# Two opening groups on all tokens, one item sequence, and a transposed input in a two-layer fp32 decoder trunk

**Profiler page.** The page is one execution under the profiler, slowest core; times in us unless marked ns, Lnnn a source line. Parts: engine busy times, 40 slices in busy tenths (PEclk is TensorE's granted clock), DMA queues, the critical chain, the costliest instruction groups (busy, mean ns, idle before and its releaser), DMA issues.

```text
span 1607.0 us, 21031 instructions
## 1 busy us (share of the span) xinstructions
PE 1565.7 (97%) x7295; PEld 1294.4 (81%) x7295; DVE 1233.3 (77%) x1167; ACT 1062.8 (66%) x1109; POOL 88.0 (5%) x93
## 2 busy tenths in 40 slices
PE   8999999999999998999999999999999999999996
PEld 6888888888888877887887887887887887887884
DVE  5664765444665587988888888888888888888886
ACT  5566553444557646777777777777777777777774
POOL 0000000000000005920000000000000000002000
PEclk9999999999999999999999999999999999999998
DMA  9753455454543354999999999999999999999991
GB/s 367 243 180 131 157 208 184 183 184 182 184 183 132 123 186 158 374 404 394 374 386 355 374 385 356 372 388 357 386 392 357 373 391 357 373 384 366 415 370 74
DMA packets 74202, 471.68 MB, mean 294 GB/s; under 512 B 9088, under 2 KB 14976, under 8 KB 19248
## 3 DMA queue, kind: packets, MB, share of 16 engines
q1 hardware_dynamic: 71648, 462.01, 75.5%
q0 software_dynamic: 2512, 9.12, 1.4%
HBM read 458.52 MB, written 12.58 MB: 293 GB/s over the span
## 4 chain that ended last, share of the span: by engine, by line
PE 92%; DVE 3%; ACT 2%; issue 2%; DMA 0%; DVEq 0%; SPq 0%; ACTq 0%
PE bank L502 29%; PE bank L504 28%; PE bank L503 28%; PE bank L711 2%; ACT w_hi L896 1%; PE bank L582 1%; PE bank L604 1%; PE bank L532 1%; PE bank L592 1%; DVE w_lo L1220 1%; DVE gates L1325 0%; PE bank L552 0%; PE bank L566 0%; DVE xg_lo L1529 0%; DVE xs L1333 0%
## 5 line engine op out<-in xcount | busy, mean ns | idle before, releaser
L1220 DVE TENSOR_TENSOR w_lo<-raw_ring,w_hi 128x2048 fp32r<-128x2048 f32 x429 | 982.8, 2293 | 225.2 <-ACT w_hi L896 210.2
L896 ACT CAST w_hi<-raw_ring 128x2048 fp32r<-128x2048 f32 x429 | 820.6, 1913 | 133.9 <-PE bank L504 131.1
L502 PE MATMUL bank<-w_hi,xg_hi 128*128 128x512 f32 x896 | 360.7, 403 | 1.3 <-DVE xg_lo L1529 1.3
L504 PE MATMUL bank<-w_hi,xg_lo 128*128 128x512 f32 x896 | 351.0, 392 | 0.0
L503 PE MATMUL bank<-w_lo,xg_hi 128*128 128x512 f32 x896 | 349.2, 390 | 0.0
L502 PE MATMUL bank<-w_hi,t_hi 128*128 128x512 f32 x656 | 263.6, 402 | 3.3 <-DVE t_lo L1248 1.9
L503 PE MATMUL bank<-w_lo,t_hi 128*128 128x512 f32 x656 | 256.0, 390 | 0.0
L504 PE MATMUL bank<-w_hi,t_lo 128*128 128x512 f32 x656 | 256.0, 390 | 0.0
L502 PE MATMUL bank<-w_hi,aT_hi 128*128 128x512 f32 x536 | 210.9, 394 | 13.0 <-DVE aT_lo L1406 13.0
L503 PE MATMUL bank<-w_lo,aT_hi 128*128 128x512 f32 x536 | 209.7, 391 | 0.0
L504 PE MATMUL bank<-w_hi,aT_lo 128*128 128x512 f32 x536 | 209.6, 391 | 0.0
(11 more groups left out here) (190 smaller groups left out, 894.4 us busy)
## 6 DMA issues: line engine op xcount, KB each, us to landing
raw_ring<-in_w_moe SPq DMA_DIRECT2D x336, 1024.0 KB, 6.0
raw_ring<-in_w_dense SPq DMA_DIRECT2D x93, 1024.0 KB, 4.8
h_rows<-kT SPq DMA_DIRECT2D x22, 256.0 KB, 5.8
gates<-h_rows SPq DMA_DIRECT2D x7, 512.0 KB, 5.7
y_rows<-gates POOLq DMA_DIRECT2D x7, 512.0 KB, 6.5
xs<-in_x SPq DMA_DIRECT2D x2, 512.0 KB, 6.0
out<-work SPq DMA_DIRECT2D x4, 256.0 KB, 2.5
qT<-in_gain_ffn POOLq DMA_DIRECT2D x1, 512.0 KB, 5.6
```

The costliest lines, as they stand in the source:

```text
L502: pe.matmul(to, l_hi, r_hi, start=first, stop=False)
L504: return pe.matmul(to, l_lo, r_hi, start=False, stop=last)
L896: act.copy(w_hi[:, u % SPLIT, :], raw_ring[:, u % RAW, :]).then_inc(s_hi, 1)
L1220: dve.tensor_tensor(w_lo[:, s, :], raw_ring[:, u % RAW, :], w_hi[:, s, :].bitcast(F32), ALU.subtract).then_inc(s_lo, 1)
```

**Old kernel.**

- time, median of 3 runs: 1613.17 us (1608.96 to 1613.25)
- the profiled execution, its own time: 1608.87 us
- its span: 1607.0 us
- TensorE matmul (PE) busy: 1565.7 us, 97%
- VectorE (DVE), ScalarE (ACT) busy: 1233.3 us, 1062.8 us
- mean granted TensorE clock: 0.995
- bytes moved by DMA: 471.68 MB

**Computes.**

```python
T, D_MODEL, D_FF_DENSE, N_EXPERTS, TOP_K, D_FF_EXPERT = 256, 1024, 2816, 8, 2, 3584
for layer in range(2):
    h = rms_norm(x, norm_mix[layer])
    proj = h @ w_in[layer]                      # q, k, v of three branches, and gates
    y_a, y_b, y_c = sliding_window(...) @ w_br_a, moba(...) @ w_br_b, dilated(...) @ w_br_c
    x = x + (gates[0] * y_a + gates[1] * y_b + gates[2] * y_c) @ w_out[layer]
    h = rms_norm(x, norm_ffn[layer])
    x = x + (swiglu(h, ...) if layer == 0 else moe_swiglu(h, ...))
return rms_norm(x, norm_final)

def moe_swiglu(h, w_router, w_gate, w_up, w_down):
    top_val, top_idx = lax.top_k(h @ w_router, TOP_K)
    combine = sum(one_hot(top_idx) * softmax(top_val))
    for e in range(N_EXPERTS):
        out = out + combine[..., e:e + 1] * ((silu(h @ w_gate[e]) * (h @ w_up[e])) @ w_down[e])
```

**Modification.** The host passes x a second time, transposed (`x_T`), and the first two units are rounded and split in four pieces each. After the second mixer, the first two groups of expert 0 are computed for all 256 tokens while the router works; their activations are then gathered by fp32 matmuls with the selection matrix. All rows of all items, those of item 0 too, go through memory: VectorE computes where each goes, ahead of the weights of the choice, and the rows of an item are transposed before the down product of the group before its last. The last down product of an item is interleaved with the first group of the next in the order of every other group. The rows that come back from memory are added to the stream inside the last item's loop.

```diff
-WARM_START, WARM_HALF, WARM_CHOICE, WARM_RANK = 12, 6, 14, 5
+WARM_START, WARM_HALF, WARM_CHOICE, WARM_RANK = 18, 6, 14, 5
 SyncE (queue of loads)
-            load_x(0)
-            sp.dma_start(ident[:], c_ident).then_inc(s_ident, 16)
             sp.dma_start(gain_col[:], gains_T).then_inc(s_gain0, 16)
+            load_xT(0)
+            fill_tiles(0)
+            load_xT(1)
+            fill_tiles(1)
...
+            for at in range(2 + 2 * RAW):
+                if at == ROWS_AT:          # ROWS_AT = 10
+                    load_rows(0)
+                step(0, at, 0, at)
...
 GpSimd
-            pool.wait_ge(s_hth, 1)
-            link(pool.tensor_scalar(h_tok[:, 0, :], h_tok[:, 0, :], rstd[:, 0:1], None, ALU.mult))
-            pool.tensor_tensor(htok_lo[:, 0, :], h_tok[:, 0, :], htok_hi[:, 0, :].bitcast(F32), ALU.subtract).then_inc(s_htl, 1)
...
+            pool.wait_ge(s_blank, 16 * (ITEMS * P // ZERO_ROWS))
+            pool.wait_ge(s_hnorm, TB)
+            pool.wait_ge(s_dest, 1)
+            for c in range(2):
+                for t in range(TB):
+                    pool.indirect_dma_start(out=h_rows, out_offset=bass.IndirectOffsetOnAxis(ap=row_to[:, c, t:t + 1], axis=0),
+                                            in_=h_tok[:, t, :], in_offset=None).then_inc(s_sent, 16)
...
 TensorE, square()
-                pe.wait_ge(s_lo, u + 1)
+                if u > 1:
+                    pe.wait_ge(s_lo, u + 1)
                 for t, to in enumerate(banks):
                     for k in range(4):
+                        if u < 2 and t == 0:
+                            if k % 2 == 0:
+                                pe.wait_ge(s_trl, 2 * u + k // 2 + 1)
+                            pe.wait_ge(*((s_tile_lo, 3 * u + k + 1) if k < 3 else (s_lo, u + 1)))
...
 TensorE, mixer()
-                if l == 0:
-                    transpose_stream(0, 0)
-                pe.wait_ge(s_trl, 16 * l + 2)
-                if l == 0:
-                    keep_warm(WARM_START, bank[7], t_hi[:, 0:2, :].rearrange("p k t -> p (k t)"))
+                if l:
+                    pe.wait_ge(s_trl, 16 * l + 2)
+                else:
+                    pe.wait_ge(s_clear, 2)
+                    keep_warm(WARM_START, bank[7], w_lo[:, SPLIT - 1, 0:COL]).then_inc(s_warm, 1)
...
 TensorE, behind mixer(1)
-            keep_warm(WARM_HALF, bank[4], warm)
-            transpose_stream(3, 1)
...
-            keep_warm(WARM_CHOICE, bank[6], warm)
...
-            keep_warm(WARM_RANK, bank[6], warm)
-            pe.wait_ge(s_htl, TB)
...
+            def gather_act(par, ready):
+
+                pe.wait_ge(s_pick, 1)
+                pe.wait_ge(s_act, ready)
+                for f in range(2):
+                    for t in range(TB):
+                        last = pe.matmul(bank[par][:, f * P:(f + 1) * P], act_tok[:, par, t, f * P:(f + 1) * P],
+                                         pick[:, t, :].bitcast(F32), start=t == 0, stop=t == TB - 1)
+                last.then_inc(s_at, 1)
...
+            def further_groups(i, sent=False, done=0):
...
+                gate_up(MOE_U0 + TAIL + 1, 1, 1, 1, xg_hi, xg_lo, moe_unit(i, TAIL + 2))
+                if sent:
+                    turn_rows(i + 1)
+                down(MOE_U0 + TAIL + 2, 0, 1, acc1, ff0(i) + (g + 1), moe_unit(i, TAIL + 3), False, False)
+
+            def next_group(i):
+
+                u = ITEM_UNITS - 1
+                pe.wait_ge(s_gal, i * 2 + 3)
+                gate_up(MOE_U0 + u, 0, 0, 1, xg_hi, xg_lo, moe_unit(i, u + 1))
+                pe.wait_ge(s_gal, i * 2 + 4)
+                act_transpose(1, 1, ff0(i + 1))
+                gate_up(MOE_U0 + u + 1, 1, 0, 1, xg_hi, xg_lo, moe_unit(i, u + 2))
+                down(MOE_U0 + u + 2, 1, 1, acc1, ff0(i + 1), moe_unit(i, u + 3), False, True)
...
-            gather(0)
-            first_group(0, 0)
-            with pe.Fori(0, SENT) as i:
-                middle(i, sent=True)
-                act_transpose(1, 1, ff0(i + 1))
-                turn_rows(i + 1)
-                last_down(i)
-                first_group(i + 1, ITEM_UNITS)
-                pe.wait_ge(s_yrow, i * 2 + 2)
...
+            pe.wait_ge(s_trl, 4 * 7 + 2)
+            square(MOE_U0, 0, [bank[0], bank[1]], lambda t, k: transpose_stream(3, 1) if (t, k) == (0, 3) else None)
+            logits()
+            square(MOE_U0 + 1, 1, [bank[0], bank[1]], lambda t, k: turn_logits() if (t, k) == (0, 2) else None)
+            square(MOE_U0 + 2, 0, [bank[6], bank[7]], lambda t, k: ranks() if (t, k) == (0, 1) else None)
+            gather_act(0, ff0(0) + 1)
+            square(MOE_U0 + 3, 1, [bank[6], bank[7]])
+            turn_rows(0)
+            down(MOE_U0 + 4, 0, 1, acc1, ff0(0) + 1, MOE_U0 + 5, True, False)
+            pe.wait_ge(s_gal, 1)
+            gate_up(MOE_U0 + 5, 0, 0, 1, xg_hi, xg_lo, MOE_U0 + 6)
+            gather_act(1, ff0(0) + 2)
+            pe.wait_ge(s_gal, 2)
+            gate_up(MOE_U0 + 6, 1, 0, 1, xg_hi, xg_lo, MOE_U0 + 7)
+            down(MOE_U0 + 7, 1, 1, acc1, ff0(0) + 2, MOE_U0 + 8, False, False)
+            group(MOE_U0 + 8, MOE_U0 + 8, 1, 1, acc1, xg_hi, xg_lo, ff0(0) + 3, 1, False)
+            further_groups(0, True, 1)
+            next_group(0)
+            with pe.Fori(1, SENT) as i:
+                second_group(i, i * 2 + 2)
+                further_groups(i, True)
+                next_group(i)
...
 ScalarE
             def round_output(i):
-                act.wait_ge(s_used, moe_unit(i, ITEM_UNITS))
                 for ch in range(2):
+                    act.wait_ge(*((s_used, moe_unit(i, ITEM_UNITS)) if ch else (s_half, i + 1)))
...
 VectorE, behind the ranks
+            dve.wait_ge(s_count, 1)
+            link(dve.tensor_scalar(r_over, bank[2][:, 0:E], float(P), None, ALU.is_gt))
+            link(dve.tensor_tensor_scan(r_cum, c_ones[:, 0:E], r_over, 0.0, ALU.mult, ALU.add))
+            link(dve.scalar_tensor_tensor(out=r_shift, in0=r_cum, scalar=float(P), in1=c_spare, op0=ALU.mult, op1=ALU.add))
+            dve.tensor_tensor(r_dest, r_rank, over(c_row, TB), ALU.add)
...
+            dve.tensor_copy(row_to[:], r_to).then_inc(s_dest, 1)
...
 VectorE, the last item
             weigh_picked(SENT)
-            middle(SENT)
-            dve.wait_ge(s_back, 16 * 2 * TB)
-            for c in range(2):
-                for t in range(TB):
-                    last = dve.scalar_tensor_tensor(out=xs[:, t, :], in0=r_row[2 * c + t], scalar=r_back_w[:, c, t:t + 1],
-                                                    in1=xs[:, t, :], op0=ALU.mult, op1=ALU.add)
-                link(last)
-            split_act(1, 1, ff0(N_EXP))
-            split_output(N_EXP - 1)
-            add_output(N_EXP - 1)
...
+            middle(SENT, fetched=True)      # calls add_row(c, t) behind each of its last four pairs of groups
+            split_act(1, 1, ff0(N_EXP))
+            split_output(SENT)
+            add_output(SENT)
```

More of the change, by code:

```diff
@@ L224, in bass_trunk @@
         s_x = [sem(f"s_x{ch}") for ch in range(2)]
+        s_xT = [sem(f"s_xT{half}") for half in range(2)]
+        s_tile = [sem(f"s_tile{k}") for k in range(2 * 3)]
+        s_tile_hi = sem("s_tile_hi")
+        s_tile_lo = sem("s_tile_lo")
+        s_clear = sem("s_clear")
+        s_warm = sem("s_warm")
         s_ident = sem("s_ident")
@@ L355, in fill @@
                 sp.dma_start(raw_ring[:, slot, :], src).then_inc(s_raw[slot], 16)
-            for u in range(MOE_U0):
+            for u in range(2, MOE_U0):
+                if u == 3:
+                    load_x(0)
+                    load_x(1)
                 if u == 4:
+                    sp.dma_start(ident[:], c_ident).then_inc(s_ident, 16)
                     for to, src in ((rope[:], c_rope), (mask[:], c_masks),
@@ L370, in _, with step, turns_from, over_to_next @@
                     sp.dma_start(h_rows[r:r + ZERO_ROWS, :].rearrange("p (s t) -> p s t", s=4), zeros).then_inc(s_blank, 16)
-                if u == 0:
-                    load_x(1)
             def load_rows(i):
                 sp.wait_ge(s_sent, 16 * 2 * TB)
-                sp.wait_ge(s_ga, i * 2)
+                if not isinstance(i, int) or i:
+                    sp.wait_ge(s_ga, i * 2)
                 sp.dma_start(x_row, h_rows[bass.ds(i * P, P), :]).then_inc(s_xrow, 16)
[L380 to L395, removed]
+            def step(i, at, e, unit):
+                fill(MOE_U0 + at, moe_unit(i, at - RAW + 1), w_moe[e, unit])
+            def turns_from(i, first, done=0):
+                with sp.Fori(done, ITEM_UNITS // RAW - 1) as turn:
+                    for q in range(first, first + RAW):
+                        fill(MOE_U0 + q, turn * RAW + moe_unit(i, q - RAW + 1), w_moe[i, turn * RAW + q])
+            def over_to_next(i):
+                load_rows(i + 1)
+                for at in range(TAIL, TAIL + 3):
+                    step(i, at, i, at)
+                for at in range(2):
```

(135 more changed lines are left out.)

359 lines of the change are left out of this document (188 added, 171 removed).

**Estimate beforehand.** TensorE was taken as the bound, its matmuls covering 97% of the span. 1613.2 - 6.5 (start) + 3 (routing) - 11 (items) - 6.5 (end) = 1592 us, range 1583 to 1603.

**Outcome.** The kernel now needs 0.92% less time.

The changed kernel takes 1596.35 us (median of 4 runs, 1595.64 to 1597.57) against 1611.14 us (4 runs, 1608.96 to 1613.25): ratio 0.9908, 95% interval 0.9892 to 0.9925, 14.8 us less. The two profiled executions lie 12.6 us apart in their spans. That of the kernel before is one of its quicker ones: its other executions are up to 6 us longer, at a granted clock of 0.992 to 0.995, which is why medians and spans differ a little. Beside the later runs the kernel before took 1613.21 us (median of 10); against that figure the gain is 16.9 us.

What follows compares the result with a forecast made beforehand.

Steps and rivals of the forecast that it cites:

- Start: Before the first weight matmul: x already transposed, unit split in quarters, warming ends at about 8.5 us; 6.5 us saved.
- Item boundaries: At seven boundaries, rows transposed ahead of a down product hide TensorE's waits for aT_lo and xg_lo: 11 us saved.
- Routing: Between the mixer's last weight matmul and expert 0: work nearly even, plus a 5 us stall for token rows; 3 us lost.
- nearly even: In routing: 11 us of warming and gather dropped, against 10.9 us of matmuls, 3 of fp32 gathers, 1 of transposed rows.
- slower case: Scatter and read land at loaded times, TensorE stalls some 15 us, clock drops, boundaries keep waits: about 1615 us; slower 0.03.
- landing times: In routing, token rows go to memory and back: four scattered writes 10.7 us to landing, one read 8.4 us.
- End: After the last item: additions moved into the loop save 3.4 us wait, 2.5 slow clock; output halves 0.5: 6.5 us.

Runs made afterwards that it cites:

- rows at hand: Changed kernel with item 0's rows read at once from input x, two places earlier in the load queue, not the scattered rows: 1588.61 us, ratio 0.9855.

**Why the prediction was right in the whole and wrong in two of its sizes and one of its reasons.**

The forecast was 1592 us, from 1583 to 1603, against 1613.2 us before: 21 us of gain. The changed kernel took 1596.35 us: 14.8 us less than the 1611.14 us of the kernel before beside it. The main cause of the gain is the order at the seven item boundaries. With that order alone put back the kernel took 1605.82 us and not 1596.35, the waits of TensorE for the remainders aT_lo (1.19 us) and xg_lo (0.19 us) came back at each boundary, and the item period went from 119.26 to 120.7 us.

**Start: forecast 6.5 us, measured 5.9.** It said that the warming matmuls would end at 8.5 us and the weights follow at once. They ended at about 7.9 us, and the first weight matmul started at 7.97 us, not at 14.41. That lead is 6.4 us. It grew by 0.8 where the eight transposes no longer stand, and waits of 0.38 and 0.35 us for the next pieces of weights, with slower first matmuls behind them, took 1.2; with smaller shifts in the mixers 5.9 us are left at their end.

**Item boundaries: forecast 11 us, measured 10.9.** It said that transposing the rows ahead of a down product would hide both waits. Both waits went, and the size is right, but the reason given fits only the shorter one, for xg_lo. The row transposes stood between the transposes of the last activation and the product that waits for aT_lo, so moving them away alone would have uncovered more of that wait. What covers it is the other part of the change: twelve matmuls of the next item's weights now stand there (2.97 us from the transposes to the product at one boundary, aT_lo ready after 2.05). The two parts were undone together only, so the share of each is not measured. A new order on ScalarE and VectorE alone does not help: with ScalarE and VectorE alone told to treat the activation first, in the kernel before, the wait for aT_lo vanished and the kernel took 24 us more (1637.01 us). The weight roundings then stood behind transposes that had not been reached.

**Routing: forecast 3 us lost, measured 8.3.** This is the step that failed most. The stretch runs from the mixer's last weight matmul to the transposes of item 0's fourth group. The forecast held that the removed warming and gather and the added 48 matmuls are "nearly even", and that one stall of 5 us for the token rows comes on top. That stall was there, 4.52 us. The sum lacked two terms that the profile shows. VectorE normalises the token rows, 2.47 us, ahead of the copy of the logits that TensorE waits for: 2.94 us of wait. And after the two stalls TensorE ran at a granted clock of 0.57 and 0.50: nine matmuls in 3.62 us and six in 2.71, 1.6 and 1.4 us more than at 0.227 each, and 0.8 us more for the transposes of the rows (1.62 us, 0.79 where no stall came first). These are 6.7 us; the stall itself came out 0.5 us shorter, and the two fp32 gathers took 1.6 us of TensorE's time (0.8 each to the start of the next matmul) and not 3, which leaves 4.8 of the 5.3 us that were missing. The Trainium skill, TensorE: Matmul & The Clock Gate, section "HAM oscillation — how this bites in real kernels", describes waits on a DMA after which the array works at its lower clock; the trace agrees for the 4.52 us wait for the rows (0.50 behind it). The prediction had put that cost into its slower case, not into the sum.

Part of the size is luck of the execution. The wait for the logits was 2.9 us in four profiles in which TensorE runs the same program up to there, and the clock behind it differed: 1.00 in the ones with the rows at hand and with the returned rows added late, 0.57 in the changed kernel's, 0.54 over 7 us in the one with the item order put back. With the scattered rows the stretch lost 6.2, 8.3 and 9.9 us at these three clocks.

The two waits do not add up as costs. With the normalisation moved behind the choice, the first wait fell to 0.54 us, the second grew to 7.8, and the kernel took 1595.43 us, about what it took with both. With the rows of item 0 read at once from other data, it took 1588.61 us, 7.7 us less, and the stretch lost nothing against the kernel before (54.6 us, 54.7 before), although the wait for the logits was still there. The execution that matches it in the clock behind that wait, with the scattered rows, took 60.9 us. So the way of the rows to memory and back, with the clock that follows, costs 6.3 us, where the forecast had 5 for the stall; most of the other 2 us of the changed kernel's 8.3 went with the lower clock behind the first wait.

**The landing times.** The forecast quoted 10.7 us for a scatter and 8.4 us for the read, from a stretch of full weight traffic, and guessed that the stall would be shorter than they imply. They were 4.1 and 3.2 us: around them the DMA moved 283 GB/s on average with pauses at 0, against 393 GB/s where the longer times were read, since the next loads of weights stood in the queue behind the read of the rows. With the rows read from other data those loads were free to go, and the same four scatters took 8.6 us (median), the first of them 3.4 and the last 11.4. The Trainium skill, DMA: Bandwidth & Descriptors, section "Latency and other measured facts", says that a lighter load on HBM makes the fixed cost smaller; the trace agrees in direction; its differences are 6.6 us for the scatter and 5.2 for the read, and how much of them is waiting behind other transfers was not told apart.

**End: forecast 6.5 us, measured 7.2 in the tail but 3.1 lost ahead of it.** The forecast counted the wait and the slow clock that go (4.58 us down to 0.92, clock 0.55 up to 1.00), and nothing for the additions in their new place. VectorE is busy 89% of the time in the items before the last, and each of four additions of 1.29 us in the last one delays aT_lo and the weight splits by about 0.6 us. With the additions put back behind the last group, the last item was 2.4 us shorter and the tail 5.8 us longer, and the kernel took 1599.57 us. The other 0.7 us of the loss ahead of the tail lie in the item's first group, where two matmuls start 0.86 us apart. In the items before it they start 0.48 us apart at the same place, against 0.227 elsewhere, so about 0.4 us belong to every item in the new order, and the rest came where the number of items is now read. What makes these gaps was not tested.

Between marks that both traces have, the gains and losses are 5.9 (start and mixers), -8.3 (routing), 10.9 (item boundaries), -3.1 (last item) and 7.2 (tail): 12.6 us, the difference of the two spans. Against the forecast the routing is 5.3 us worse, the last item 3.1, the start 0.6, the boundaries 0.1, and the tail 0.7 better: 8.4 us between the spans' 12.6 and the forecast's 21. The medians differ by 14.8 us, so of that 8.4 they show 6. The total stayed in the range because the three gains came out near their sizes; the two sizes that were wrong both went to the slower side.

**What to carry to other kernels.**

Where three engines feed one another through short rings, look for other work that the waiting engine can do at a joint before telling the feeding engines to serve it first. Here the first removed waits of 1.2 us, and the second cost 24 us: ScalarE, which takes its work in order, stood still for 2.56 us until TensorE reached the transposes, and rounded no weights meanwhile. When useful work is put in place of idle time, list what the same engines do for the critical chain in the meantime (here a 2.5 us normalisation in front of a 0.4 us copy), and put the lower clock after a stall into the sum (here 2.2 us after one of 4.5). A longer piece of work on an engine that is 90% busy was not free in either place; here 1.29 us cost 0.6 us in the loop and 1.5 us at the end, wait and clock together.

**What the runs showed of the hardware.**

The same wait of about 2.9 us on TensorE had three outcomes. In the profile of the changed kernel the clock behind it was 0.57 for 3.7 us. With the item order put back it was 0.54 for 7 us. With the rows at hand and with the returned rows added late it was 1.00. TensorE's program is the same up to there in all four. The windows of the profiles with the returned rows added late and with the item order put back:

```profile
609.50:613.20 3.70, 3.70 (x18) 3.07 (x17) 3.12 (x18) 0.21 (x2) 0.00 (x0) 1.00 0.30 126
...
609.50:616.50 7.00, 6.68 (x18) 5.30 (x19) 5.34 (x19) 1.69 (x3) 0.00 (x0) 0.54 0.23 96
```

Nine matmuls took 3.62 us in the first of these cases, 1.6 us more than at full clock. Longer stalls (4.52 us in the changed kernel, 4.58 at the end of the kernel before, 3.48 at a boundary of the kernel with ScalarE and VectorE reordered) were each followed by the lower clock: 0.50, 0.55 and 0.58.

Four fp32 matmuls of 128x128 by 128 columns, which gather an activation, are eight instructions in the trace. They are listed at 1.05 us in all, and the next matmul starts 0.81 us after the first of them; the forecast had put two such gathers at 3 us.

In the changed kernel, where no load of weights is under way, the four scatters (128 rows of 4 KB each) landed 3.4, 4.6, 3.6 and 4.6 us after their issue began. In the kernel with the rows at hand, where such loads are issued beside the last three, these landed after 9.1, 8.1 and 11.4 us.
